# A streaming encoder layer on eight cores: weights handed over as contiguous pieces for the conversion to bf16

## Chip, cores and metric

The kernel runs on the 8 cores of one Trainium2 chip; each core works on one of the 8 prompt streams and two of the 16 sample streams, and all hold all weights. There is no traffic between cores. The metric is the device time of the slowest core in microseconds (us). Lay-out work on the host, ahead of the launch, is not part of it.

## What is computed

One layer, in float32 on the host's side, in bf16 with float32 sums on the chip:

```
x = x + 1/2 * post1(SwiGLU_1(pre1(x)))
h = pre2(x); [q|k|v|u|gv|ga|gb] = h @ w_in
  A: sliding-window attention (window 128), sinks, relative bias
  B: gated MLP over chunks of 128 positions, W_s per channel group
m = sigmoid(ga) * (A @ w_branch_attn) + sigmoid(gb) * (B @ w_branch_gmlp)
x = x + post2(m @ w_out)
x = x + 1/2 * post3(SwiGLU_2(pre3(x)))
```

The pre and post norms are RMS norms. d_model is 1024, d_ff 2816, w_in has 5376 columns; a core has 4096 prompt rows and 32 sample rows. Weights come as float32.

## The kernel before

**Weights.** All weights of the layer are cut into 99 pieces of 128 x 2048 elements (list PIECES): 33 for each of the two FFNs (11 of the gate and 11 of the up matrix in turn, then 11 of the down matrix) and 33 for the mixer between them (kv, q, gv, u, ga and gb in turn, ba and bg in turn, o). At the start POOL issues a DMA from DRAM to DRAM for each piece (L378), which reads float32 from the weight tensor and writes bf16 into the scratch tensor wsc. A q piece takes four DMAs, as its columns come from four places. Eight such conversions may be in flight (NCONV, semaphores conv0 to conv7); POOL waits for the eighth last one before it issues the next. Each conversion is a strided picture of the source: a gate piece reads 128 x 8 runs of 256 elements, a down piece 256 runs of 1024.

**Ring.** Every phase loads its 33 pieces again from wsc into ring, which has 6 slots of 128 x 2048 bf16 in SBUF. next_piece issues such a load on SP's queue (L400), behind waits for the conversion of that piece and for the matmuls that used the slot before.

**Tiles and phases.** The rows are one sample tile S (two streams of 16 rows in 64 columns) and eight prompt tiles of 512 rows. The order is written out: F1 of S, F1 of tile 0, F1 of tile 1, M of S, M of tile 0, F2 of S, F2 of tile 0; then for each tile n from 1 to 7 M of n, F1 of n + 1, F2 of n. F1 and F2 are the FFNs, M is the mixer. Each phase needs all 33 of its pieces, and S needs them as much as a prompt tile does.

**Start.** SP issues the small loads first (L299, L300): the identity, gains, LayerNorm rows, tables, caches, gcol (three DMAs of 128 x 8 single elements) and wsTs_f (eight DMAs of 16 x 16 single elements). All share the semaphore dinit, and whoever reads one of them waits for all. POOL issues the sample rows and two tiles of x (L327), then the conversions. The first FFN of S is interrupted after its fourth piece by late_init, which makes the attention's bias tables: SP stores a table to DRAM and loads it back twice into bufE (L410, L416, each load of 128 x 16 x 128 elements in runs of 512 bytes), and PE and DVE work on it (L407 to L449).

The line L565 is the matmul of the gate and up pieces and of most of the mixer, L612 that of the down pieces, L527 the square with which a post-norm begins, L404 and L405 the first readers of small loads on DVE and ACT.

Of the kernel before, what the change touches and what calls it, by code (L numbers as in the profile page):

```python
# [15 lines left out]
D = 1024  # L16
DFF = 2816
NFC = 22
INW = 5376
# [6 lines left out]
NCONV = 8  # L26
# [98 lines left out]
def piece_list():  # L125
    pcs = []
    for f in (1, 2):
        ffn = []
        for j in range(11):
            ffn.append(("g%d" % f, j))  # L130
            ffn.append(("u%d" % f, j))
        for j in range(11):
            ffn.append(("d%d" % f, j))
        if f == 1:
            pcs += ffn
            pcs.append(("kv", 0))
            for nm in ("q", "gv", "u"):
                for j in range(4):
                    pcs.append((nm, j))
            for j in range(4):  # L140
                pcs.append(("ga", j))
                pcs.append(("gb", j))
            for j in range(4):
                pcs.append(("ba", j))
                pcs.append(("bg", j))
            for j in range(4):
                pcs.append(("o", j))
        else:
            pcs += ffn
    return pcs  # L150


PIECES = piece_list()
NPIECE = len(PIECES)


def build_program():
    nc = bass.Bass("TRN2", target_bir_lowering=False)

    def din(name, shape, dt=F32):  # L160
        return nc.dram_tensor(name, list(shape), dt, kind="ExternalInput").ap()

    def dout(name, shape, dt=F32):
# [5 lines left out]
    cv = din("cv", [2, 128, 128])  # L169
    tbl = din("tbl", [32, 16])  # L170
    gains = din("gains", [6, D])
    W = {
        "g1": din("f1g", [D, DFF]), "u1": din("f1u", [D, DFF]), "d1": din("f1d", [DFF, D]),
        "g2": din("f2g", [D, DFF]), "u2": din("f2u", [D, DFF]), "d2": din("f2d", [DFF, D]),
        "win": din("win", [D, INW]), "ba": din("wba", [D, D]), "bg": din("wbg", [D, D]), "o": din("wo", [D, D]),
    }
    sinks = din("sinks", [1, 16])
    lng = din("lng", [1, D])
    lnb = din("lnb", [1, D])
# [14 lines left out]
    wsc = nc.dram_tensor("wsc", [NPIECE, 128, 2048], BF16, kind="Internal").ap()  # L194
# [6 lines left out]
    POOL = Eng("POOL", tr)  # L201
# [3 lines left out]
    def ds(key):  # L205
        if key not in dsem:
            dsem[key] = DmaSem(key)
        return dsem[key]

    with ExitStack() as es:  # L210
        def sb(name, shape, dt):
            return es.enter_context(nc.sbuf_tensor(name, list(shape), dt))
# [5 lines left out]
        gb = sb("gb", [128, 3, D], F32)  # L218
# [116 lines left out]
        if NPT > 1:  # L335
            x_load(1)

        def conv_aps(i):
            kind, j = PIECES[i]
            dst = wsc[i]  # L340
            if kind in ("g1", "u1", "g2", "u2"):
                return [(dst.rearrange("p (kc n) -> p kc n", kc=8),
                         W[kind][:, j * 256:(j + 1) * 256].rearrange("(kc p) n -> p kc n", p=128))]
            if kind in ("d1", "d2"):
                return [(dst.rearrange("p (fc n) -> p fc n", fc=2),
                         W[kind][j * 256:(j + 1) * 256, :].rearrange("(fc p) n -> p fc n", p=128))]
            if kind in ("ba", "bg"):
                return [(dst.rearrange("p (kc n) -> p kc n", kc=8),
                         W[kind][:, j * 256:(j + 1) * 256].rearrange("(kc p) n -> p kc n", p=128))]
            if kind in ("o", "gv"):  # L350
                src = W["o"] if kind == "o" else W["win"]
                c0 = (j // 2) * 512 + (0 if kind == "o" else 2304)
                k0 = (j % 2) * 4
                return [(dst.rearrange("p (kc n) -> p kc n", kc=4),
                         src[:, c0:c0 + 512].rearrange("(kc p) n -> p kc n", p=128)[:, k0:k0 + 4, :])]
            win = W["win"]
            if kind == "q":
                res = []
                d3 = dst.rearrange("p (kc n) -> p kc n", kc=8)
                for lc in range(2):  # L360
                    c = 2 * j + lc
                    for g in range(2):
                        col = (g * 8 + c) * 64
                        res.append((d3[:, :, lc * 128 + g * 64:lc * 128 + (g + 1) * 64],
                                    win[:, col:col + 64].rearrange("(kc p) n -> p kc n", p=128)))
                return res
            base = {"kv": 1024, "u": 1280, "gv": 2304, "ga": 3328, "gb": 4352}[kind]
            c0 = base + j * 256
            return [(dst.rearrange("p (kc n) -> p kc n", kc=8),
                     win[:, c0:c0 + 256].rearrange("(kc p) n -> p kc n", p=128))]  # L370

        nconv = 0
        wsc_events = {}
        for i in range(NPIECE):
            for (d_ap, s_ap) in conv_aps(i):
                k = nconv % NCONV
                nconv += 1
                ev = POOL.emit(lambda e, d_ap=d_ap, s_ap=s_ap: e.dma_start(out=d_ap, in_=s_ap),  # L378
                               writes=[("convsem", k)], dma=ds("conv%d" % k))
                wsc_events.setdefault(i, []).append(ev)  # L380

        state = {"n": 0, "cur": None}
        PHASE_BASE = {"F1": 0, "M": 33, "F2": 66}
# [694 lines left out]
    return nc  # L1078


_CACHE = {}


# [49 lines left out]
```

How the kernel before makes its waits and increments, by code:

```python
            def run(e):  # L1064
                for it in eng_rec.items:
                    if it[0] == "w":
                        e.wait_ge(sems[it[1]], it[2])
                    else:
                        ins = it[1](e)
                        ins.then_inc(sems[it[2][0]], it[2][1])
```

## Time and profile before

| what | us |
|---|---|
| median of 3 runs | 3809.18 |
| lowest and highest run | 3805.38, 3809.29 |
| profiled execution: span of core 0, the slowest | 3841.8 |
| spans of the other seven cores in it | 3788.0 to 3831.1 |
| PE busy in that span | 3306.3 (86%) |
| ring loads (queue 1), 891 of 512 KB | 4.0 median to landing |
| conversions (queue 0), 111 DMAs | 20.9 to 80.1 median to landing, by source |

The page gives no time for the profiled execution but its span. Rows below are of core 0. Queue 0 is POOL's (software_dynamic), queue 1 SP's (hardware_dynamic); for a conversion the bytes of the queue are the bf16 bytes that are written, and twice as many are read. The share of a queue is the time that its packets took, as a share of 16 DMA engines over the stretch, so two queues can add up to more than 100%.

### The profile page before, as it was taken

The page shows a single profiled execution, that of the slowest core. Times are in us where ns is not written, and L with a number is a line of the kernel's source. Part 1 is how long each engine was busy: PE and PEld are TensorE (multiplying, and loading weights), DVE is VectorE, ACT ScalarE, POOL GpSimd, SP SyncE. Part 2 cuts the span into 40 slices and gives each one's busy share as a digit, 9 for nine tenths or more (in the row PEclk, how much of TensorE's full clock was granted, in tenths as well). Part 3 has the DMA queues.
Part 4 walks back from the last instruction along what each step waited for, and adds up shares of the span by engine and source line. Part 5 has one row for each costly group of instructions (what it writes and reads, how often), then busy time and mean ns, then how long its engine had stood idle before and what let it go on. Part 6 is the DMA issues. An engine that isn't in the chain of part 4 may idle for free.

```text
span 3841.8 us, 50824 instructions; the slowest of 8 cores (3788.0 to 3841.8 us)
## 1 busy us (share of the span) xinstructions
PE 3306.3 (86%) x17014; PEld 1538.6 (40%) x17326; DVE 1102.5 (29%) x2580; ACT 1016.3 (26%) x1638; POOL 521.9 (14%) x415
## 2 busy tenths in 40 slices
PE   0239976878989998999989998999899999999976
PEld 0124443344434443444444443444344444444433
DVE  0212223442323223322332322322332233223221
ACT  0012112422242125122432224212522243222320
POOL 1111000100031002200220022100320022001300
PEclk9759986789999999999999998899999999999988
DMA  9999999986524443444434452344344443444322
GB/s 158 152 199 198 200 208 197 148 218 189 185 78 140 140 143 121 133 147 147 139 121 143 137 181 72 120 144 147 121 133 148 143 152 110 145 143 158 96 92 103
DMA packets 244110, 562.27 MB, mean 146 GB/s; under 512 B 38944, under 2 KB 115088, under 8 KB 243856
## 3 DMA queue, kind: packets, MB, share of 16 engines
q1 hardware_dynamic: 140192, 472.97, 39.5%
q0 software_dynamic: 103664, 86.03, 15.7%
q8 instruction: 145, 2.38, 0.3%
q14 instruction: 109, 0.89, 0.1%
HBM read 593.61 MB, written 69.13 MB: 173 GB/s over the span
## 4 chain that ended last, share of the span: by engine, by line
PE 75%; issue 6%; DMA 5%; DVE 5%; ACT 4%; another core or an unknown queue 3%; POOL 1%; DVEq 0%; ACTq 0%; SPq 0%; POOLq 0%
PE ps L565 45%; PE ps L612 16%; PE ps L786 3%; PE ps L972 2%; PE ps L704 2%; DMA ring<-wsc 2%; PE ps L705 2%; PE ps L706 1%; ACT tmpB L488 1%; DMA wsc<-f1g 1%; DMA wsc<-f1d 1%; PE ps L725 1%; DMA wsc<-f1u 1%; ACT tmpB L527 1%
## 5 line engine op out<-in xcount | busy, mean ns | idle before, releaser
L565 PE MATMUL ps<-hT,ring 128*128 128x512 bf16 (+1 forms) x8532 | 1809.6, 372 | 183.1 <-DVE bufABC L600 62.3
L565 PEld LDWEIGHTS ps<-hT,ring 128*128 128x128 bf16 x8712 | 814.4, 102 | 1136.8 <-issue 331.6
L612 PE MATMUL ps<-ring,bufABC 128*128 128x512 bf16 (+1 forms) x2842 | 638.7, 383 | 35.6 <-DMA ring<-wsc 31.0
L598 ACT ACTIVATE sgt<-ps 128x512 f32<-128x512 f32 (+1 forms) x396 | 219.0, 554 | 1112.5 <-PE ps L565 860.6
L600 DVE TENSOR_TENSOR bufABC<-ps,sgt 128x512 bf16<-128x512 f32 (+1 forms) x396 | 250.2, 639 | 840.9 <-PE ps L565 719.3
L612 PEld LDWEIGHTS ps<-ring,bufABC 128*128 128x128 bf16 (+1 forms) x2904 | 285.5, 99 | 384.9 <-issue 52.7
L527 ACT ACTIVATE tmpB<-ps 128x1024 bf16<-128x1024 f32 (+1 forms) x99 | 101.4, 1024 | 1018.2 <-PE ps L612 646.4
L533 DVE TENSOR_TENSOR tmpA<-ps,gb 128x1024 f32<-128x1024 f32 (+1 forms) x51 | 62.3, 1221 | 732.5 <-PE ps L612 573.5
L540 POOL TENSOR_SCALAR tmpA<-tmpA,rstd 128x1024 f32<-128x1024 f32 x20 | 22.4, 1121 | 1697.2 <-DVE tmpA L533 1697.2
L708 ACT ACTIVATE PT<-ps 128x512 bf16<-128x512 f32 (+2 forms) x268 | 149.1, 572 | 133.8 <-PE ps L706 127.3
L510 PE MATMUL ps<-identb,hbuf 128*128 128x128 bf16 (+1 forms) x792 | 53.7, 230 | 109.2 <-ACT hbuf L496 109.0
L565 PE MATMUL ps<-bufE,ring 128*128 128x512 bf16 (+1 forms) x567 | 127.2, 370 | 7.2 <-DMA ring<-wsc 6.6
L565 PE MATMUL ps<-bufABC,ring 128*128 128x512 bf16 (+1 forms) x562 | 128.0, 369 | 5.1 <-DMA ring<-wsc 3.4
L972 PE MATMUL ps<-ring,bufD 128*128 128x512 bf16 (+1 forms) x513 | 117.8, 388 | 13.6 <-POOL bufD L959 8.9
L786 PE MATMUL ps<-ring,hT 128*128 128x512 bf16 (+1 forms) x520 | 118.0, 385 | 9.5 <-DMA ring<-wsc 9.1
L514 DVE TENSOR_TENSOR hT<-ps,gcol 128x1024 bf16<-128x1024 bf16 (+1 forms) x99 | 112.7, 1199 | 6.0 <-PE ps L510 5.9
L917 POOL TENSOR_TENSOR bufE<-stmp,bufABC 128x512 bf16<-128x512 f32 x56 | 63.6, 1156 | 334.3 <-DVE stmp L913 331.9
L488 ACT ACTIVATE tmpB<-xbuf 128x1024 bf16<-128x1024 f32 x96 | 101.2, 1054 | 18.2 <-POOL xbuf L542 6.2
L706 PE MATMUL ps<-biasHL,identb 128*128 128x512 bf16 (+1 forms) x260 | 101.7, 391 | 4.1 <-issue 4.1
L496 ACT ACTIVATE hbuf<-xbuf,rstd 128x1024 bf16<-128x1024 f32 x96 | 102.1, 1137 | 4.6 <-DVE rstd L479 4.6
L704 PE MATMUL ps<-bufABC,kT 64*128 64x512 bf16 x252 | 101.1, 401 | 0.0
L510 PEld LDWEIGHTS ps<-identb,hbuf 128*128 128x128 bf16 (+1 forms) x792 | 50.6, 104 | 115.8 <-issue 111.3
(162 smaller groups left out, 2190.1 us busy)
## 6 DMA issues: line engine op xcount, KB each, us to landing
ring<-wsc SPq DMA_DIRECT2D x891, 512.0 KB, 4.0
xbuf<-xp POOLq DMA_DIRECT2D x8, 2048.0 KB, 10.7
yp<-xbuf POOLq DMA_DIRECT2D x32, 512.0 KB, 7.2
wsc<-win POOLq DMA_DIRECT2D x17, 512.0 KB, 68.5
wsc<-f1g POOLq DMA_DIRECT2D x11, 512.0 KB, 53.5
wsc<-f1u POOLq DMA_DIRECT2D x11, 512.0 KB, 58.9
wsc<-f1d POOLq DMA_DIRECT2D x11, 512.0 KB, 64.8
wsc<-f2g POOLq DMA_DIRECT2D x11, 512.0 KB, 63.1
```

Source lines behind the costliest of these rows:

```text
L488: ACT.emit(lambda e: e.activation(out=junk[:P, :], in_=tl.xap(tt), func=AF.Square, accum_out=ssq[:P, tt:tt + 1]), reads=tl.xcells(tt), wri ...
L514: DVE.emit(lambda e: e.tensor_tensor(out=hT[:, :, tt * 128:tt * 128 + P], in0=bankbf(b).rearrange("p (c t) -> p c t", c=8)[:, :, 0:P], in1 ...
L527: ACT.emit(lambda e: e.activation(out=junk[:P, :], in_=ps[:P, tt * 1024:(tt + 1) * 1024], func=AF.Square, accum_out=ssq[:P, tt:tt + 1]), r ...
L565: ins = e.matmul(out=bank(b)[:, 0:NC], lhsT=ring[:, slot, kc * 256 + lc * 128:kc * 256 + (lc + 1) * 128], rhs=rhs_buf[:, kc, 0:NC], start= ...
L598: ACT.emit(lambda e, bg_=bg_, sp_=sp_: e.activation(out=sgt[:, sp_, 0:NC], in_=bank(bg_)[:, 0:NC], func=AF.Silu), reads=pcell(bg_), writes ...
L600: DVE.emit(lambda e, bu_=bu_, sp_=sp_, fc=fc: e.tensor_tensor(out=act[:, fc, 0:NC], in0=bank(bu_)[:, 0:NC], in1=sgt[:, sp_, 0:NC], op=ALU. ...
L612: ins = e.matmul(out=bank(b)[:P, :], lhsT=act[:, 2 * j + lc, tt * 128:tt * 128 + P], rhs=ring[:, sd_, lc * 1024 + half * 512:lc * 1024 + ( ...
L704: e.matmul(out=o, lhsT=bk["lhsT"], rhs=rhs_q, start=True, stop=False)
L706: return e.matmul(out=o, lhsT=bk["idl"], rhs=bk["bl"], start=False, stop=True)
L708: ACT.emit(lambda e: e.activation(out=PT[p0:p0 + pn, gpar, bi, :, 0:Q], in_=bank(b)[p0:p0 + pn, 0:NQ].rearrange("p (g q) -> p g q", g=4), ...
L786: ins = e.matmul(out=bank(b0 + half)[:P, :], lhsT=hT[:, kc, tt * 128:tt * 128 + P], rhs=ring[:, gvslots[2 * half + j2], kcl * 512:(kcl + 1 ...
L972: ins = e.matmul(out=bank(b)[:P, :], lhsT=mT[:, kc, tt * 128:tt * 128 + P], rhs=ring[:, s_o, kcl * 512:(kcl + 1) * 512], start=(kc == 0), ...
```

## The change

The host writes the pieces one behind the other into one tensor, wall, of 99 x 128 x 2048 float32, each in the order that wsc has. The ten weight tensors are no longer inputs. A conversion is one DMA from wall[i] to wsc[i] for each piece, q pieces too. Sizes and order of the pieces, the eight semaphores, the ring and all work behind it are untouched.

```diff
-    W = {
-        "g1": din("f1g", [D, DFF]), "u1": din("f1u", [D, DFF]), "d1": din("f1d", [DFF, D]),
...
-    }
+    wall = din("wall", [NPIECE, 128, 2048])
...
-        def conv_aps(i):
-            kind, j = PIECES[i]
-            dst = wsc[i]
-            if kind in ("g1", "u1", "g2", "u2"):
-                return [(dst.rearrange("p (kc n) -> p kc n", kc=8),
-                         W[kind][:, j * 256:(j + 1) * 256].rearrange("(kc p) n -> p kc n", p=128))]
...
         for i in range(NPIECE):
-            for (d_ap, s_ap) in conv_aps(i):
-                k = nconv % NCONV
-                nconv += 1
-                ev = POOL.emit(lambda e, d_ap=d_ap, s_ap=s_ap: e.dma_start(out=d_ap, in_=s_ap),
-                               writes=[("convsem", k)], dma=ds("conv%d" % k))
-                wsc_events.setdefault(i, []).append(ev)
+            k = nconv % NCONV
+            nconv += 1
+            ev = POOL.emit(lambda e, i=i: e.dma_start(out=wsc[i], in_=wall[i]),
+                           writes=[("convsem", k)], dma=ds("conv%d" % k))
+            wsc_events.setdefault(i, []).append(ev)
...
+def piece_rows(w, k0, nk, c0, n):
+
+    return w[k0 * 128:(k0 + nk) * 128, c0:c0 + n].reshape(nk, 128, n).transpose(1, 0, 2).reshape(128, nk * n)
+
+
+def lay_out_weights(w):
+
+    out = np.empty((NPIECE, 128, 2048), np.float32)
...
```

On POOL, at the end of F1's conversions and the start of the mixer's, before: each row is a DMA with the shape of its destination as built, rows first, the last number the elements of a contiguous run.

```order
L378 DMA wsc<-f1g 1024x1x256
L378 DMA wsc<-f1u 1024x1x256
L378 DMA wsc<-f1d 256x1x1024 x11
L378 DMA wsc<-win 1024x1x256
L378 DMA wsc<-win 1024x1x64 x16
L378 DMA wsc<-win 512x1x512 x4
L378 DMA wsc<-win 1024x1x256 x12
L378 DMA wsc<-wba 1024x1x256
```

POOL from its first DMA on, with the change:

```order
L328 DMA xsb<-xs 16x1024
L329 DMA xsb<-xs 16x1024
L323 DMA xbuf<-xp 128x4x1024 x2
L339 DMA wsc<-wall 16x16384 x99
L604 DMA nks<-kvst 16x128
L606 DMA nvs<-kvst 16x128
```

The 111 conversions of five shapes have become 99 of one shape, 16 rows of 16384 elements, in the same place between the loads of x and the first stores.

On SP, the small loads at the start, before; they are issued from the first microsecond on, while POOL issues x and the first conversions:

```order
L299 DMA gcol<-gains 128x8x1 x3
L300 DMA lngb<-lng 128x1024
L300 DMA lnbb<-lnb 128x1024
L300 DMA bsb<-bsd 128x512
L300 DMA esink<-sinks 128x16
L300 DMA bufD<-tbl 32x16
L300 DMA bufD<-ohd 32x384
L300 DMA bufD<-jd 128x192
L300 DMA bufD<-wsd 128x4x128
L300 DMA bufD<-ck 128x2x128
L300 DMA bufD<-cv 128x2x128
L299 DMA wsTs_f<-wsd 16x16x1 x8
```

The end of the same list on SP and what is queued behind it, with the change:

```order
L295 DMA wsTs_f<-wsd 16x16x1 x8
L361 DMA ring<-wsc 128x2048 x4
L371 DMA tsc<-bufD 16x384
L377 DMA bufE<-tsc 128x16x128 x2
L361 DMA ring<-wsc 128x2048 x887
```

Nothing on SP moved: both programs have these rows in this order (ahead of gcol stand identf, 128x128, and gb, 128x3x1024). Only the waits ahead of the first loads of the four q pieces went from four semaphores to one.

## Rows read from the trace of the kernel before

**Rows 1.** The page, 40 equal slices of the span: PE and DMA busy in tenths.

```profile
PE   0239976878989998999989998999899999999976
...
DMA  9999999986524443444434452344344443444322
```

**Rows 2.** POOL's conversions by source: count, ns min/median/max, first and last start (us).

```profile
L378 POOL DMA_DIRECT2D wsc<-f1g x11: 837/837/1594, 5.6 to 126.3; - x11
...
L378 POOL DMA_DIRECT2D wsc<-f2d x11: 648/648/660, 712.4 to 765.6; - x11
```

**Rows 3.** Timeline of ACT, L527, first square of a post-norm: start, us, instruction [idle].

```profile
281.32 1.02 ACT L527 ACTIVATE tmpB<-ps 64x1024 bf16<-64x1024 f32 x1 [46.62 <-PE ps L612]
...
818.10 1.02 ACT L527 ACTIVATE tmpB<-ps 128x1024 bf16<-128x1024 f32 x1 [40.40 <-PE ps L972]
...
886.03 1.02 ACT L527 ACTIVATE tmpB<-ps 64x1024 bf16<-64x1024 f32 x1 [17.14 <-PE ps L612]
...
1005.25 1.02 ACT L527 ACTIVATE tmpB<-ps 128x1024 bf16<-128x1024 f32 x1 [36.42 <-PE ps L612]
```

**Rows 4.** Waits, 0 to 300 us: total us, times, longest.

```profile
POOL wsc L378 <- DMA wsc<-f1g: 100.0, 11, 22.0
...
ACT L405 <- DMA wsTs_f<-wsd: 76.5, 1, 76.5
DVE identb L404 <- DMA wsTs_f<-wsd: 74.3, 1, 74.3
...
PE ps L419 <- DMA bufE<-tsc: 58.9, 2, 35.8
```

**Rows 5.** Timeline of SP's queue, 0 to 300 us: start, us taken to issue.

```profile
1.98 22.58 SPq L299 DMA_DIRECT2D gcol<-gains  x3
...
44.86 21.66 SPq L299 DMA_DIRECT2D wsTs_f<-wsd  x8
```

**Rows 6.** DMA queues, 15 to 25 us: packets, MB, share of 16 engines.

```profile
q0 software_dynamic: 769, 3.08, 93.6%
q1 hardware_dynamic: 769, 0.00, 4.3%
```

**Rows 7.** DMA queues, 757 to 795 us.

```profile
q0 software_dynamic: 1291, 2.49, 55.2%
q1 hardware_dynamic: 1293, 4.71, 46.6%
```

**Rows 8.** DMA queues, 27 to 66 us.

```profile
q0 software_dynamic: 5335, 2.81, 69.0%
q1 hardware_dynamic: 5114, 2.01, 44.2%
```

**Rows 9.** DMA queues, 715 to 750 us (queue 1 has no packet in it).

```profile
q0 software_dynamic: 5464, 3.76, 107.0%
```

**Rows 10.** DMA queues, 0 to 27 us.

```profile
q1 hardware_dynamic: 1572, 1.64, 34.6%
```

**Rows 11.** DMA queues, 850 to 865 us (queue 0 has no packet in it).

```profile
q1 hardware_dynamic: 1283, 4.66, 89.9%
```

**Rows 12.** Timeline of PE in F1 of S: late_init's matmuls.

```profile
90.00 1.46 PE L407 MATMUL ps<-bufD 32*16 32x384 f32 x2
127.26 6.69 PE L419 MATMUL ps<-bufE,bufD 128*128 128x512 f32 x8 [35.80 <-DMA bufE<-tsc]
157.09 5.44 PE L419 MATMUL ps<-bufE,bufD 128*128 128x512 f32 x8 [23.14 <-DMA bufE<-tsc]
...
171.79 1.09 PE L441 MATMUL ps<-identf,bufD 128*128 128x128 f32 x4 [8.68 <-DVE bufD L439]
```

**Rows 13.** Chain of waits, 525 to 1010 us: start, us, what.

```profile
528.33 13.87 DMA ring<-wsc
...
604.68 11.71 DMA ring<-wsc
618.24 13.29 DMA ring<-wsc
...
651.47 9.27 DMA ring<-wsc
```

**Rows 14.** Windows (PE, PEld, DVE, ACT, POOL busy; PEclk, DMA share, GB/s).

```profile
350.00:400.00 50.00, 49.74 (x252) 23.66 (x256) 7.29 (x8) 2.90 (x5) 4.18 (x5) 1.00 1.08 207
```

More of the change, by code:

```diff
@@ L171, in build_program @@
     gains = din("gains", [6, D])
-    W = {
-        "g1": din("f1g", [D, DFF]), "u1": din("f1u", [D, DFF]), "d1": din("f1d", [DFF, D]),
-        "g2": din("f2g", [D, DFF]), "u2": din("f2u", [D, DFF]), "d2": din("f2d", [DFF, D]),
-        "win": din("win", [D, INW]), "ba": din("wba", [D, D]), "bg": din("wbg", [D, D]), "o": din("wo", [D, D]),
-    }
+    wall = din("wall", [NPIECE, 128, 2048])
     sinks = din("sinks", [1, 16])
@@ L336, in build_program @@
             x_load(1)
-        def conv_aps(i):
-            kind, j = PIECES[i]
-            dst = wsc[i]
-            if kind in ("g1", "u1", "g2", "u2"):
-                return [(dst.rearrange("p (kc n) -> p kc n", kc=8),
-                         W[kind][:, j * 256:(j + 1) * 256].rearrange("(kc p) n -> p kc n", p=128))]
[L344 to L370, printed above, removed]
         nconv = 0
@@ L1078, in build_program @@
     return nc
+def piece_rows(w, k0, nk, c0, n):
+    return w[k0 * 128:(k0 + nk) * 128, c0:c0 + n].reshape(nk, 128, n).transpose(1, 0, 2).reshape(128, nk * n)
+def lay_out_weights(w):
+    out = np.empty((NPIECE, 128, 2048), np.float32)
+    base = {"kv": 1024, "u": 1280, "ga": 3328, "gb": 4352}
+    for i, (kind, j) in enumerate(PIECES):
+        if kind in ("g1", "u1", "g2", "u2", "ba", "bg"):
+            out[i] = piece_rows(w[kind], 0, 8, j * 256, 256)
+        elif kind in ("d1", "d2"):
+            out[i] = piece_rows(w[kind], 2 * j, 2, 0, D)
+        elif kind == "o":
+            out[i] = piece_rows(w["o"], (j % 2) * 4, 4, (j // 2) * 512, 512)
+        elif kind == "gv":
+            out[i] = piece_rows(w["win"], (j % 2) * 4, 4, 2304 + (j // 2) * 512, 512)
+        elif kind == "q":
+            cols = [(g * 8 + 2 * j + lc) * 64 + d for lc in range(2) for g in range(2) for d in range(64)]
+            out[i] = piece_rows(w["win"][:, cols], 0, 8, 0, 256)
+        else:
+            out[i] = piece_rows(w["win"], 0, 8, base[kind] + j * 256, 256)
+    return out
 _CACHE = {}
@@ L1104 @@
         "tbl": f(rel_bias_table), "gains": f(norm_gains[0]),
-        "f1g": f(ffn1_w_gate[0]), "f1u": f(ffn1_w_up[0]), "f1d": f(ffn1_w_down[0]),
-        "f2g": f(ffn2_w_gate[0]), "f2u": f(ffn2_w_up[0]), "f2d": f(ffn2_w_down[0]),
-        "win": f(w_in[0]), "wba": f(w_branch_attn[0]), "wbg": f(w_branch_gmlp[0]), "wo": f(w_out[0]),
+        "wall": lay_out_weights({
+            "g1": f(ffn1_w_gate[0]), "u1": f(ffn1_w_up[0]), "d1": f(ffn1_w_down[0]),
+            "g2": f(ffn2_w_gate[0]), "u2": f(ffn2_w_up[0]), "d2": f(ffn2_w_down[0]),
+            "win": f(w_in[0]), "ba": f(w_branch_attn[0]), "bg": f(w_branch_gmlp[0]), "o": f(w_out[0])}),
         "sinks": f(attn_sinks[0]).reshape(1, 16), "lng": f(gmlp_ln_g[0]).reshape(1, D), "lnb": f(gmlp_ln_b[0]).reshape(1, D),
```

## The prediction, made blind

> **What bounds the kernel now.** I read the forty slices of the page first [rows 1]: PE is nearly idle for three slices of 96 us and mostly busy from the fourth on, while the DMA engines are at 90% or more in the first eight slices, at 80% in the ninth, and at 20 to 60% behind it. So there are two kernels in one: about 800 us in which the DMA engines are the bound, and 2,800 us in which PE is. The change touches the conversions alone, so only the first part can move. The conversions are issued from 5.6 us to 765.6 us [rows 2], and the marks at which a tile leaves a phase (the square of the post-norm) stand at 281, 818, 886 and 1,005 us [rows 3]: the last is the first FFN pair's end for tile 0, behind which everything is as in later tiles.
>
> Next, what is waited for in the first 300 us [rows 4]: POOL, between conversions, for earlier conversions; and DVE's cast of the identity (74 us) and ACT's first instruction (77 us) for the last of the small loads at the start. All small loads share one semaphore, so the cast, the transposes and every matmul need the last of them, wsTs_f. SP issues these loads in order, and needs 22.6 us to get rid of three gcol loads and 21.7 us for the eight wsTs_f loads [rows 5]: it is the queue ahead of them that is slow.
>
> Then how two DMA queues share the engines, since that is what a longer run changes. Between 15 and 25 us queue 0 (POOL's) moves 4 KB pieces of x and queue 1 (SP's) the 4-byte pieces of gcol: 769 packets of each, though one kind takes 93.6% of the engines' time and the other 4.3% [rows 6]. Between 757 and 795 us queue 0 has conversions of d2 (2 KB written) and queue 1 ring loads (4 KB): 1,291 and 1,293 [rows 7]. Between 27 and 66 us it is 5,335 and 5,114 [rows 8]. Where both queues have work, then, they take turns, one packet each, whatever its length. And a packet is one contiguous run of the instruction: the d2 conversions have 256 rows of 1,024 elements.
>
> Last, the rate. A conversion reads 1.05 MB and writes 0.52 MB in DRAM; the queue's row counts what is written. Conversions almost alone, mostly with 1 KB read runs: 3.76 MB written in 35 us [rows 9], so 11.28 MB of DRAM traffic, 322 GB/s. Those of d2, with 4 KB read runs, beside ring loads: (3 x 2.49 + 4.71) MB in 38 us [rows 7], 320 GB/s. Four times the run length moved no more bytes.
>
> **What the change does, part by part.** The rewritten sources have the same bytes, so ring loads, matmuls and tiles stay as they are. 111 POOL instructions become 99 (the four q pieces had four DMAs each). POOL's own time is nothing: it waits between conversions in both. For a q piece SP waits on one semaphore instead of four; no instruction moves past another on SP.
>
> What counts is the shape that the order shows: a conversion is now 16 rows of 16,384 elements, one row for each DMA engine, not 128 rows of 2,048. If a packet is still one run, it reads 64 KB and writes 32 KB, and one such packet goes by between two packets of queue 1.
>
> Step 1, the small loads. Their shapes give 128 + 384 + 3,072 + 5 x 128 + 64 + 512 + 512 + 2,048 = 7,360 packets, of which 1,572 are done by 27 us [rows 10], when the 4 MB of x ahead of the conversions are through. 5,788 are left, 362 for each engine. The conversions have 99 packets for each engine. With turns of one packet, 99 of the 362 get through before the conversions end. So nothing starts until all 99 pieces are converted; now they end before 77 us, each behind a packet of 512 B.
>
> Step 2, the time of the conversions. By the nearest rows, 1.573 MB at 320 GB/s is 4.9 us a piece [rows 7, 9]; 99 pieces take 485 us. The lower bound is the ring loads alone, 4.66 MB read in 15 us or 311 GB/s [rows 11], with writes for nothing: 1.05 MB in 3.4 us, 334 us in all. I take 4.9, since the same operation with two run lengths gave the same bytes. So conversions end at 27 + 485 = 512 us, and with an estimated 15 us for the 263 small packets left over (now 5,114 / 16 = 320 for each engine take 39 us beside conversions [rows 8]) work starts at 527 us; at the lower bound at 376.
>
> Step 3, what is left then, without conversions beside it. FFN 1 of the sample tile: FFN 2 of the same tile takes 886 - 818 = 68 us [rows 3]. It also has the set-up of biases: PE's pieces of that stand from 90 to 172 us [rows 12], 82 us, of which 59 are two waits for bufE loads [rows 4]; without a conversion before each of their packets I estimate 10 us for the two, so 33. Together 101 us. The rest, from the mark at 281 to that at 1,005, is 724 us now; on the chain of waits stand four waits for ring loads of 13.9, 11.7, 13.3 and 9.3 us [rows 13], 48 together, of which 7 stay. So 683. PE-bound tiles gain nothing, as PE is full there with conversions beside it [rows 14].
>
> Sum: 527 + 101 + 683 = 1,311 us against 1,005, so 306 us longer. At the lower bound 155 us. The profiled execution is one of the slowest core, with a span of 3,841.8 us, 33 above the median of 3,809; its first 1,005 us are the ones that I change, so I put the difference on the median: 3,809 + 306 = 4,115 us.
>
> Where the cover was: before, conversions hid beside full PE phases, 240 us of the first FFN for tiles 0 and 1. Now they stand ahead of all work and those phases leave the DMA engines at half load. To be no slower, work would have to start at 1,005 - 784 = 221 us, so a piece would have to take 1.8 us, twice as fast as the fastest row.
>
> **Two rules beside the rows.** The trace shows strict turns of one packet [rows 6 to 8]. The Trainium skill (DMA: Bandwidth & Descriptors, Queues, rings and completion order) says that an engine drains a whole packet from a ring, typically 9 to 17 descriptors, before it switches. In the trace the records of both queues come out one to one, which speaks against more than one a turn here. The result of such a rule is the first rival. The same page (Why small descriptors are slow) gives each packet a fixed overhead, which speaks for long runs; the two rates of 322 and 320 GB/s do not show it.
>
> **The rivals.** *Turns of several small packets.* If queue 1 moved, say, 13 packets a turn, the 362 need 28 turns, 137 us, and work starts at 164. FFN 1 of the sample tile then needs 4,096 packets of bufE and 33 x 128 of the ring, 20 turns each; 40 turns of 4.9 us and 55 us of ring time bring its mark to 415 instead of 281. With 57 us more in the next two phases and 41 us less later it ends 150 us late: 3,960 us. Against it: the equal counts.
>
> *The long run is cut into packets of 4 KB.* Then turns are as for d2, 0.31 us for a conversion's packet. The 362 and the 256 of bufE take 192 us, the 33 ring loads 4.2 us each (9.0 of 0.524 MB in 38 us [rows 7]), 139 us: the mark at 281 moves to 358, and tiles 0 and 1 lose 21 and 17 us since 4.2 us a load is too slow for PE. About 105 us late: 3,915 us. For it: the trace holds no conversion's packet over 2 KB written. It is not what the instruction says.
>
> *Faster.* If turns go by bytes for long runs, queue 1 is not held up; and if long runs cut the writes' cost so that the traffic of the first 803 us, 257 MB at 320 GB/s, goes at 347 (the ring loads alone, 311 GB/s at 89.9% of the engines' time [rows 11]), it ends 63 us sooner, of which PE's full phases let some 50 through: 3,760 us. It decides where a queue-1 packet waits for less than it does now. For it: the ring loads' rate. Against it: 4 bytes waited for 4 KB, at any cost.
>
> *The change does nothing*: same bytes, same rate, and turns that come out as before: 3,809 us.
>
> **How the numbers follow.** My forecast has a chance of 0.60, with 3,965 to 4,180 as its own range: from 3.4 us a piece to 5.5, a tenth above the row. Turns of several packets 0.12, cut runs 0.10, faster 0.11, no change 0.04, still slower than 4,180 0.03. The range of 8 in 10 runs from 3,870 to 4,180 and leaves out faster, no change and the tail. 0.2%, 7.6 us, is about what can be told from no change: faster 0.11, same 0.04, slower 0.85.
>
> **What would show it.** Right: the cast of the identity waits some 500 us for wsTs_f; PE has nothing to do for the first five slices, then runs through; all 99 conversions are issued by about 500 us; queue 0 has 16 packets of 32 KB a conversion; until about 510 us the two queues' packet counts agree; ring loads then land in some 4 us, and the marks from tile 0 on keep their distances of 118 to 122 us. Wrong: packets of 4 KB written (step 1 falls by its turns), queue 1 with many times the packets of queue 0, or conversions at under 3.4 us (step 2).

## The result, and the profile after

The changed kernel is slower: 4146.24 us median of 5 runs against 3809.18 us. Now and then an execution of any of these kernels is held back on one die by several per cent, so all times, ratios and ranges from here on are of the other executions, which for the changed kernel took 4127.42, 4135.44 and 4146.24. Their ratio to the kernel before is 1.0844 with a 95% interval of 1.081 to 1.0879. The forecast was 4,115 us, with a range of 3,870 to 4,180. The profiled execution took 4135.44 us; its slowest core is core 5, with a span of 4133.9.

The page of the changed kernel: the forty slices (here 103 us each), and two of the costliest groups (busy, mean ns | idle time before, and what ended it).

```profile
PE   0000049978969899989998999899999999999977
...
DMA  9999964444264344434443444344434442444323
...
L365 DVE CAST identb<-identf 128x128 bf16<-128x128 f32 x1 | 0.2, 227 | 514.2 <-DMA wsTs_f<-wsd 514.2
...
L366 ACT ACT_TABLE_LOAD x1 | 1.3, 1283 | 516.4 <-DMA wsTs_f<-wsd 516.4
```

Against [rows 1]: PE does nothing at all for five slices, where it was thinly used for three, and the DMA engines, which were full for eight slices, are full for five and then mostly at 20 to 60%. The part that the DMA engines bound got shorter and the program longer, since nothing lies beside that part any more. L365 and L366 are L404 and L405 of before: the cast that waited 74.3 us [rows 4] waits 514.2.

SP's timeline, 0 to 560 us (start, us taken to issue), shows where the small loads sat:

```profile
1.98 23.65 SPq L295 DMA_DIRECT2D gcol<-gains  x3
25.67 145.97 SPq L296 DMA_DIRECT2D lngb<-lng  x1
...
276.40 110.99 SPq L296 DMA_DIRECT2D bufD<-ck  x1
...
429.05 84.45 SPq L295 DMA_DIRECT2D wsTs_f<-wsd  x8
513.61 2.59 SPq L361 DMA_DIRECT2D ring<-wsc  x4
```

gcol goes as in [rows 5], since x is beside it in both. The load behind it, one instruction, takes SP 146 us, and wsTs_f 84.5 instead of 21.7. The DMA queues say why, 100 to 400 us (the first line counts the packets of all queues by size; then packets, MB, share of 16 engines):

```profile
DMA packets 3900, 33.13 MB, mean 110 GB/s; under 512 B 2596, under 2 KB 2596, under 8 KB 2925
...
q0 software_dynamic: 1949, 31.92, 95.0%
q1 hardware_dynamic: 1950, 1.20, 3.8%
```

One to one, as in [rows 6 to 8], with the time 95 to 4. 3900 - 2925 = 975 packets are of 8 KB or more; 31.92 MB over them is 32.7 KB, so they are whole rows of 16,384 bf16 elements, 16 for each of 61 conversions. The other 974 of queue 0 are small ones that I had not counted; they come up below. The packets by their start times show the turns themselves. At 200.687 us queue 1 moves 4 bytes, at 200.690 queue 0 its 4 bytes, at 200.709 queue 1 again 4 bytes, at 200.715 queue 0 a row of 32,768 bytes; and at no moment from 100 to 400 us are the two counts more than 10 apart, over 16 engines.

What followed, by ACT's first square of each post-norm, core 5 (L488; L527 before):

```profile
619.75 1.02 ACT L488 ACTIVATE tmpB<-ps 64x1024 bf16<-64x1024 f32 x1 [15.80 <-PE ps L573]
...
954.39 1.02 ACT L488 ACTIVATE tmpB<-ps 64x1024 bf16<-64x1024 f32 x1 [18.33 <-PE ps L933]
...
1136.55 1.02 ACT L488 ACTIVATE tmpB<-ps 128x1024 bf16<-128x1024 f32 x1 [40.17 <-PE ps L933]
...
1321.02 1.02 ACT L488 ACTIVATE tmpB<-ps 128x1024 bf16<-128x1024 f32 x1 [36.42 <-PE ps L573]
```

The first mark is 338 us later than on core 0 of before, the last 316 [rows 3]. From there to its span's end core 5 needs 4133.9 - 1321.0 = 2,813 us; core 0 of before needed 3841.8 - 1005.3 = 2,837. These 24 us are not the change's: cores 0 and 1 of before stand apart (2,837 and 2,833 us, at mean granted clocks of 0.930 and 0.926), the other six need 2,803 to 2,807, and all eight with the change 2,801 to 2,813. The whole loss lies ahead of the first mark, and 23 us of it come back by the last.

### The profile page after: what moved, and what is told of

It reads as the page before. It is cut to its first block, busy times and chain, and to the rows that moved or that the text cites. A ratio compares the mean times of both kernels' runs of the same rounds, so it can differ in the third digit from the quotient of the medians.

```text
span 4133.9 us, 51100 instructions; the slowest of 8 cores (4103.7 to 4133.9 us)
## 1 busy us (share of the span) xinstructions
PE 3285.5 (79%) x17326; PEld 1529.2 (37%) x17326; DVE 1102.1 (27%) x2580; ACT 1016.0 (25%) x1638; POOL 481.5 (12%) x403
## 4 chain that ended last, share of the span: by engine, by line
PE 70%; SPq 12%; issue 5%; DVE 5%; ACT 4%; DMA 1%; POOL 1%; DVEq 0%; ACTq 0%; POOLq 0%
PE ps L526 41%; PE ps L573 15%; SPq L296 10%; PE ps L747 3%; SPq L295 3%; PE ps L933 2%; PE ps L666 2%; PE ps L665 2%; ACT tmpB L449 2%; PE ps L667 1%; PE ps L686 1%; DMA ring<-wsc 1%; PE ps L471 1%; PE ps L535 1%; ACT tmpB L488 1%
## 5 line engine op out<-in xcount | busy, mean ns | idle before, releaser
L488 ACT ACTIVATE tmpB<-ps 128x1024 bf16<-128x1024 f32 (+1 forms) x99 | 101.4, 1024 | 967.4 <-PE ps L573 614.6
L365 DVE CAST identb<-identf 128x128 bf16<-128x128 f32 x1 | 0.2, 227 | 514.2 <-DMA wsTs_f<-wsd 514.2
L457 ACT ACTIVATE hbuf<-xbuf,rstd 128x1024 bf16<-128x1024 f32 x96 | 102.1, 1137 | 4.6 <-DVE rstd L440 4.6
## 6 DMA issues: line engine op xcount, KB each, us to landing
gb<-gains SPq DMA_DIRECT2D x1, 1536.0 KB, 15.1
```

The costliest lines, as they stand in the source:

```text
L488: ACT.emit(lambda e: e.activation(out=junk[:P, :], in_=ps[:P, tt * 1024:(tt + 1) * 1024], func=AF.Square, accum_out=ssq[:P, tt:tt + 1]), r ...
```

## The experiments

**Theory.** Each engine gives the two queues one packet in turn, whatever the length; so what counts is how many packets of SP's queue stand against how many of the conversions'. **First rival**: the loss is the late small loads (their 4-byte packets), nothing else. **Second rival**: the new source lay-out or the long run makes conversions themselves slower. Marks named below are ACT's first square, as above.

**Length of the run alone.** Three kernels keep the host's lay-out and the 99 conversions, and leave a gap behind every run, so that a run is what it would be without merging: 8 KB read and 4 KB written, 4 and 2 KB, 1 KB and 512 B. The diff is that of the first; the others have 256 rows of 1,088 elements, of which 1,024 are read, and 1,024 rows of 320, of which 256 are read.

```diff
-    wall = din("wall", [NPIECE, 128, 2048])
+    wall = din("wall", [NPIECE, 128, 2112])
...
-            ev = POOL.emit(lambda e, i=i: e.dma_start(out=wsc[i], in_=wall[i]),
+            ev = POOL.emit(lambda e, i=i: e.dma_start(out=wsc[i], in_=wall[i][:, 0:2048]),
```

> The changed kernel, but each row of a piece is padded by 64 elements in the host's tensor, so that a conversion keeps 128 rows: 8 KB read and 4 KB written per packet, 8 packets an engine instead of 1. Theory (one packet of each queue by turns, 320 GB/s of DRAM traffic): a conversion's packet lasts 0.61 us, the 362 small packets of an engine need 222 us, so DVE's cast of the identity runs at about 250 us instead of 514; the conversions still end near 545 us, and the sample tile's first post-norm stands at about 575 us (620 in the changed kernel, 281 before); time about 4090 us. Rival (the cost is that of 64 KB packets alone, and 4 KB ones share fairly): the first post-norm near 281 us, 3810 us.

> The same with 256 rows of 1024 elements a conversion: 4 KB read and 2 KB written per packet, as the down pieces have it in the kernel before. Theory of turns: a conversion's packet lasts 0.31 us, the cast of the identity at about 140 us, the sample tile's first post-norm at about 385 us, tiles 0 and 1 lose some 20 us each because a ring load takes 4.2 us beside conversions; about 3930 us. Rival (only the length of the source's runs in DRAM counts, long runs are good): not slower than 3810 us.

> The same with 1024 rows of 256 elements: 1 KB read and 512 bytes written per packet, as most pieces have it in the kernel before, but from the host's pieces. Theory of turns: the new layout on the host is harmless by itself, all of the loss comes from the packets' length; the cast of the identity at about 77 us, the sample tile's first post-norm at 260 to 285 us, 3790 to 3810 us. Rival (the place of the pieces in DRAM, 16 engines reading in step from one block, is part of the loss): conversions slower than 4.9 us a piece when alone, and over 3850 us.

| written per packet | median time, us | ratio, 95% interval | cast waits, us | first mark, us |
|---|---|---|---|---|
| 32 KB (the change) | 4135.44 | 1.081 to 1.0879 | 514.2 | 619.75 |
| 4 KB | 4086.35 | 1.0715 to 1.0757 | 240.7 | 570.22 |
| 2 KB | 3953.69 | 1.0365 to 1.0406 | 150.5 | 409.49 |
| 512 B | 3837.70 | 1.007 to 1.0108 | 72.3 | 302.35 |
| mostly 512 B (before) | 3809.18 | | 74.3 | 281.32 |

A ratio is to executions of the kernel before that were made with it. The time falls with the length of the packet while the bytes and the host's order of them stay, which speaks against the second rival; only some 10 us of the last row may be the lay-out's own, as the end of this section says. The turns are to be seen in each. DMA queues, 100 to 200 us, of the 4 KB kernel, then of the 2 KB kernel, 60 to 130 us:

```profile
q0 software_dynamic: 2867, 10.44, 90.7%
q1 hardware_dynamic: 2846, 1.21, 9.0%
```

```profile
q0 software_dynamic: 3102, 5.99, 76.3%
q1 hardware_dynamic: 3100, 1.99, 22.1%
```

And the rate: 3 x 10.44 MB in 100 us is 313 GB/s beside 12 of queue 1, with 4 KB written; the change, 3 x 31.92 in 300 us, 319 GB/s. Sixty-four times the run length of 1 KB [rows 9] moved no more bytes per second, and no fewer. A 4 KB kernel's turn lasts 100 us / (2867 / 16) = 0.56 us; the small loads that each engine still had to move at 27 us, 362 by my count, need 203 at that, and the cast came 214 us after 27.

The last row of the three was missed by some 28 us; that is taken up at the end.

**The small loads out of the way.** POOL waits for all small loads before the first conversion.

```diff
+        POOL.wait_ev(Ev("dinit", dinit.count))
         for i in range(NPIECE):
```

> The changed kernel with one wait more: POOL issues the first conversion when all small loads have landed. Theory (queue 1 gets one packet for each 64 KB packet, whatever it carries): small loads done by about 45 us, conversions then take 485 us and end near 530; but the first ring loads need 8 turns of 4.9 us each and the two loads of the bias tables 256 turns an engine, more than the conversions have, so the sample tile's first post-norm stands at 600 to 620 us all the same, about 4130 us. Rival (only the lock of the small loads costs time): the sample tile runs beside the conversions, first post-norm before 400 us, under 3950 us.

Measured: 4104.70, 4105.82 and 4142.51 us, ratio 1.082 (1.0748 to 1.0891), first mark 596.59. The waits, 0 to 600 us (total, times, longest):

```profile
PE ps L381 <- DMA bufE<-tsc: 374.3, 2, 329.7
...
DVE identb L366 <- DMA wsTs_f<-wsd: 40.7, 1, 40.7
```

The cast is 474 us earlier and the mark 23. This fells the first rival: with the small loads gone, the next packets of the same queue wait. A load of bufE has 2,048 runs of 512 B, 128 for each engine, and waits 330 us.

**Fewer small packets.** The host lays out gcol and wsTs_f as well, so that they load in 160 runs and not in 5,120; once with the conversions of the change, once with those of before.

```diff
-        for i3 in range(3):
-            init_load(gcol[:, i3, :], gains[2 * i3, :].rearrange("(kc p) -> p kc", p=128), ...)
+        init_load(gcol[:].rearrange("p i k -> p (i k)"), gct, ...)
...
-            for g in range(4):
-                init_load(wsTs_f[half:half + 16, g, :], wsd[g, 0:16, 0:16].rearrange("i j -> j i"), ...)
+            init_load(wsTs_f[half:half + 16, :, :].rearrange("p g i -> p (g i)"), wst, ...)
```

> The changed kernel with the same two small inputs laid out by the host: about 2,400 small packets, 150 for each engine, and not 7,360. Theory (one packet a turn): 98 of the 150 are through at 27 us, as before, the other 52 wait for one 4.9 us record each, so the cast comes at 27 + 52 x 4.9 = 282 us and not at 514. But the first weight loads stand in the same turns, one 4.9 us record for each of their packets, until the conversions end at about 512; so the first mark stays at 590 to 600 us (619.75 in the changed kernel) and the time at about 4,120. Rival (the late small loads are the whole loss, and weights flow once they are in): mark at 282 + 104 = 386 us, time about 3,915.

> The kernel before, with one thing changed: the gains (gcol) and the spatial weights (wsTs_f), which it loads as 4-byte elements, come from the host laid out, so that the small loads are about 2,400 packets and not 7,360. The conversions are those of before. Theory (a queue's turn is one packet, so what the small loads cost is their number of packets): the cast to identb, which came at about 74 us, comes at 30 to 45 us; the conversions then bound the first FFN (33 pieces in 220 us), so of those 30 to 45 us some 25 reach the end: 3,785 us, first post-norm mark at about 255 us (281 on core 0 of before). Rival (the conversions alone set the first FFN): cast early, mark and time as before, 3,809.

With the conversions of the change: ratio 1.0788 (1.0716 to 1.086), 4108.17 and 4129.99 us; mark at 602.82, as the theory has it and not at 386. But the cast waited 199.1 us, not 282: the price of a turn was wrong. DMA queues of this kernel, 27 to 201 us:

```profile
q0 software_dynamic: 1564, 20.16, 98.1%
q1 hardware_dynamic: 1565, 0.86, 2.5%
```

Of the 20.16 MB some 1.81 are still x (4.33 MB in all, 2.52 moved by 27 us), 440 packets of 4 KB. The rest, 18.35 MB, is 35 conversions, which have 560 rows; but 1,124 packets are left for them, twice as many. What the others are shows over whole programs. Queue 0's rows, whole span, of the changed kernel, of the 4 KB, the 2 KB and the 512 B kernel:

```profile
q0 software_dynamic: 12384, 86.03, 13.5%
```

```profile
q0 software_dynamic: 23472, 86.03, 13.2%
```

```profile
q0 software_dynamic: 36144, 86.03, 13.4%
```

```profile
q0 software_dynamic: 112176, 86.03, 16.6%
```

Between neighbours lie 11,088, 12,672 and 76,032 packets, over 99 pieces 112, 128 and 768, just the difference of the rows: 16, 128, 256 and 1,024. But if the change has 975 large packets among 1,949 for 61 pieces, a piece has 32: its 16 rows and 16 more, one for each engine at each DMA. The kernel in which POOL waits first says the same of queue 1. DMA queues, 0 to 45 us:

```profile
q1 hardware_dynamic: 7728, 3.65, 44.2%
q0 software_dynamic: 1120, 4.33, 29.3%
```

7,728 is 7,360 and 16 for each of 23 loads. Over the whole span of the changed kernel it comes out to the packet:

```profile
q1 hardware_dynamic: 140192, 472.97, 35.2%
```

The shapes give 891 x 128 + 2 x 2,048 + 16 + 7,360 = 125,520 runs, and the rest is 14,672, 16 for each of the 917 loads (891 of the ring, 2 of bufE, 1 of tsc, 23 small ones). These small packets take turns like all others: so two packets of queue 1, not one, go by for each conversion, one in 2.45 us on average. That gives the cast of this kernel too. Its small loads are 2,400 + 15 x 16 = 2,640 packets, of which 1,107 are through at 27 us; 96 are left for each engine, some 28 of them beside x, and the other 68 at 2.45 us are 167 us of the 172 that the cast came after 27. The 128 runs of bufE and their own small packet are 129 turns, 316 us of the 330 measured in the kernel before this. The small packets of queue 0 are of 4 bytes each in the trace (2,416 over the span). What they carry it doesn't say; that they stand one per engine and DMA fits a completion notice, which is only argued.

With the conversions of before: ratio 0.9989 (0.9973 to 1.0005). The cast waited 44.3 us instead of 74.3, yet the first mark is at 279.91 (core 1; before, core 1 at 271.70 and core 0 at 281.32). Here my expectation fell and its rival held: in the kernel before the first FFN waits for its own conversions. SP's queue waits, 0 to 300 us, of this kernel:

```profile
SPq L1066 <- DMA wsc<-f1d: 64.1, 11, 7.2
...
SPq L1066 <- DMA wsc<-f1g: 24.2, 3, 13.5
...
SPq L1066 <- DMA wsc<-f1u: 16.0, 3, 6.8
```

Together that is 104.3 us. Before it was 50.9 on core 0 and 18.8 on core 1, all for f1d, so the 30 us that the cast gave, and more, went there.

**The first FFN without conversions.** A kernel meant to beat both: its 33 pieces of F1 of S go straight from contiguous float32 into ring slots, POOL's queue converting on the way, and SP stores each slot to wsc for later tiles; the other 66 pieces follow in runs of 512 B. The small inputs are laid out as above, which alone was worth nothing.

```diff
+            if state.get("direct"):
+                POOL.emit(lambda e: e.dma_start(out=ring[:, slot, :], in_=wfirst[i]),
+                          writes=[("ring", slot)], dma=ds("first%d" % slot))
+                k = i % NCONV
+                ev = SP.emit(lambda e: e.dma_start(out=wsc[i], in_=ring[:, slot, :]),
+                             reads=[("ring", slot)], writes=[("stsem", k)], dma=ds("store%d" % k))
...
+            for i in range(33, NPIECE):
+                k = i % NCONV
+                ev = POOL.emit(lambda e, i=i: e.dma_start(out=wsc[i].rearrange("p (c n) -> (p c) n", n=256),
+                                                          in_=wall[i - 33][:, 0:256]), ...)
```

> A kernel meant to beat both. The 33 pieces of the first FFN of the first tile are not converted in DRAM first: GpSimd's queue loads each as one contiguous f32 block straight into its ring slot, converting on the way, and SyncE stores the bf16 slot to DRAM for the later tiles. The other 66 pieces are converted in DRAM in the background after these, in 1,024 rows each with 512 written bytes, as in the run of 512 B. The small loads are laid out by the host. Theory: the cast at 30 to 45 us; 33 loads at about the 4.9 us a piece that the conversions of 1.573 MB took (these move 1.573 MB too, and store 0.524 MB again) end at about 210 us; first mark at 215 to 245 us (281 on core 0 of before), time 3,735 to 3,775. Rival (a converting load into SBUF takes 8 us or more a piece, or the mixer's weights come late because their conversions start only after the direct loads): mark at 300 or later, or the second mark over 140 us behind the first; 3,830.

Measured: ratio 0.9931 (0.99 to 0.9961), 3780.09 to 3812.89 us, median of these 3789.88: faster than before, by 26 us (0.0069 x 3,818, the median of the kernel before beside it) and not by the 35 to 75 expected. The first mark is right, 238.91; the cast waited 54.4, not 30 to 45. From 145 to 215 us the direct loads and the stores of the slots take turns:

```profile
q0 software_dynamic: 2070, 7.54, 73.7%
q1 hardware_dynamic: 2076, 7.59, 28.6%
```

That is 70 / 14.4 = 4.9 us a piece (7.54 MB of 0.524), the price of the conversions, store included. Behind it the lead shrinks from 42 us at the first mark to 33 at the last (972.25 on core 7 against 1005.25 on core 0): the second phase takes 129 us, where it took 118; what holds it was not taken apart.

**The 28 us of the 512 B kernel.** In it SP's queue waits 78.1 us for conversions in the first 310 us, where before it waited 50.9 for f1d. The down pieces had 256 rows before and 1,024 there, so a kernel with the lay-out of the host and the run lengths of before was run.

```diff
+def run_of(i):
+    return {"d1": 1024, "d2": 1024, "gv": 512, "o": 512}.get(PIECES[i][0], 256)
...
+            n = run_of(i)
+            src = walls[n][sum(run_of(h) == n for h in range(i))][:, 0:n]
+            ev = POOL.emit(lambda e, i=i, n=n, src=src: e.dma_start(out=wsc[i].rearrange("p (c n) -> (p c) n", n=n), in_=src),
```

> The host's lay-out of the changed kernel, but with the run lengths of the kernel before: rows of 1,024 elements for the down pieces (2 KB written), 512 for gv and o, 256 for all others (q too, where before had 64). All 1,024-row pieces of the run of 512 B stay, so only 22 down and 8 other pieces differ from that run. Theory (a turn is one packet, so only the number of packets counts, and the down pieces with their 256 rows were what kept the first FFN's conversions ahead of SP's loads): first mark 275 to 285 us (302 in the run of 512 B), time 3,800 to 3,815, as before. Rival (it is the host's lay-out itself, its gaps between rows or one tensor, that costs the 28 us): first mark at about 302, time about 3,838.

It took 3825.88 and 3839.56 us, too few for an interval, and both above the theory's 3,815; the kernel before beside it had a median of 3811.35. First marks are at 290.25, 290.54 and 294.61 (cores 3, 0 and 7), between the two expectations; the same cores of the 512 B kernel have 302.35, 298.02 and 298.42. So the run lengths of the down, gv and o pieces are some 4 to 12 us of it at that mark. Another 8 to 12 us there (the same three cores of before have 282.73, 281.32 and 282.58) stay open: the gaps between the runs and the place of the weights in DRAM differ from before in both kernels, and no run here takes these apart.

## Why the prediction was right, and where its sizes were off

**The bound.** As forecast, only the first part moved: what follows the last mark shown takes 2,801 to 2,813 us on all cores, as on six of the eight before.

**Step 1, turns and their effect.** Right in kind and in result: strict turns, 32 KB packets, nothing starts until the last conversion. The size was off by half, as each conversion lets two packets of queue 1 by and not one, and the count was short by the loads' own small packets: 7,728 - 1,572 = 6,156 were left, 385 for each engine and not 362. 198 of them go by in 99 conversions, not 99, which still isn't 385. So the result stood, and with some luck: in the kernel with 165 in all for each engine the cast came at 199 us. What is left over took less than forecast: the first reader started at 514 to 516 us and not 527. DMA queues of the changed kernel, 500 to 505 and 510 to 515 us, the turn from one to the other:

```profile
q0 software_dynamic: 35, 0.56, 84.8%
q1 hardware_dynamic: 38, 0.02, 3.0%
```

```profile
q1 hardware_dynamic: 1612, 0.18, 25.3%
```

At 1,612 in 5 us the 187 left for each engine are 9 us of work, not the 15 that I had estimated for 263.

**Step 2, the rate.** Right. POOL's conversions of the changed kernel (count; ns min/median/max; first and last start):

```profile
L339 POOL DMA_DIRECT2D wsc<-wall x99: 486/486/537, 5.5 to 479.6; - x99
```

The ninth is issued at 34.87 us, the 99th at 479.62, so 444.75 us for 90 pieces, 4.94 us a piece in place of 4.9. The lower bound of 3.4 us, writes for nothing, was not approached. The Trainium skill (DMA: Bandwidth & Descriptors, Why small descriptors are slow) gives each packet a fixed overhead. Between 1 KB and 64 KB read, the rates here, 322 and 319 GB/s, show none that reaches the time.

**Step 3, what is left.** F1 of S without conversions took 619.75 - 516 = 104 us, where 101 were forecast, and the bufE waits 17.5 us, where 10 were. The rest from the first mark to the last took 701 us, not 683, and this is the step that was mis-sized. I had taken 41 of 48 us of ring waits as given back. It was 23: 18.5 in M of S (633.70 - 521.93 = 111.8 us on core 0 of before; 93.3 now), 2.2 in M of tile 0 (184.4, now 182.2), 2.7 in F2 of S. Two things were overlooked. In M of S ring waits remain when no conversion is left. From the chain of waits, 861 to 954 us, of the changed kernel (start, us, what):

```profile
867.53 6.83 DMA ring<-wsc
...
937.89 7.18 DMA ring<-wsc
```

By line the ring's share of the chain there is 15.1% of 93 us, 14 us, where it was 34.7% of 112 us, 39 us. And M of tile 0 did not follow its waits at all. Windows of before, 634 to 818 on core 0 and 634 to 805 on core 3, and after, 954 to 1137 and the mixer of tile 1, 1321 to 1490 (PE, PEld, DVE, ACT, POOL busy; PEclk, DMA share, GB/s):

```profile
634.00:818.00 184.00, 164.47 (x793) 72.31 (x810) 70.79 (x173) 57.12 (x86) 17.58 (x26) 0.87 1.05 172
```

```profile
634.00:805.00 171.00, 149.72 (x809) 67.68 (x810) 70.72 (x173) 57.12 (x86) 17.52 (x26) 0.98 1.07 173
```

```profile
954.00:1137.00 183.00, 166.07 (x814) 72.70 (x813) 70.78 (x173) 57.77 (x87) 0.00 (x0) 0.87 0.30 100
1321.00:1490.00 169.00, 156.09 (x873) 71.66 (x872) 62.79 (x159) 68.90 (x105) 40.90 (x29) 0.98 0.38 128
```

The DMA share fell from full to 0.30, and the 184 us stayed. The granted clock is 0.87 in both stretches, and PE has 164 to 166 us of work in it; the mixer of a later tile, at 0.98, takes 169 us for all. Core 3 of before settles which of the two counts: beside the same full DMA engines (1.07) its granted clock was 0.98, PE had 150 us of work, and its M of tile 0 took 171 us (634.11 to 805.22). So PE at a clock that is, in the mean, between its two levels of 1.2 and 2.4 GHz holds this phase on core 0 of before and core 5 of after, and not the ring. What precedes it is M of S, with PE busy 55 of 93 us at 0.61 (core 5); but core 3 of before came out of an M of S at 0.59 (522 to 634 us), so that phase alone doesn't decide the clock, and what does stays open.

**The sum.** 514 to 516 and not 527 (-12), 104 and not 101 (+3), 701 and not 683 (+18): 1,321 and not 1,311, so the sum is nearer than its terms, as the first offsets more than half of the other two. The measured difference of the medians, 4135.44 - 3809.18 = 326 us, is above the 316 of the marks; the changed kernel's executions alone spread over 19 us, and the difference of the fastest is 4127.42 - 3805.38 = 322.

**The rivals.** *Turns of several packets*: equal counts, such as 1949 and 1950, could also come from equal batches, but the order of the packets at 200.687 us, and counts that are never more than 10 apart over 16 engines, show turns of one. The Trainium skill's section Queues, rings and completion order on the same page would give turns of several; no run here shows more than one. *Cut runs*: the size count shows 975 packets of 32.7 KB. Built by itself, as d2's packets (4 KB read, 2 KB written) for all pieces, this case gave 3,954 us, where I had worked out 3,915 (its terms, 77, 21 and 17 us, add up to 115 late and not the 105 that I wrote). *Faster*: fell with the rate. *Nothing*: fell with the turns.

## What to carry to other kernels

Where two DMA queues share engines, count packets, not bytes: while both have work, each packet of one waits for one packet of the other, however long, so a queue with n packets on an engine waits n times the other's packet. A background transfer that work has to get past should have short runs, or stand behind the foreground's loads, as 66 of the 99 pieces did in the one kernel that was faster; before lengthening a run, look whether the rate in the trace depends on run length at all (here it did not, from 1 KB to 64 KB). And removing the first victim of such a queue (the small loads) shows only who stands behind it.

## What the runs showed of the hardware that I had not expected

- Each DMA has, besides its runs, one small packet (4 bytes, on POOL's queue) for each of the 16 engines, and it takes a turn: 32 packets for 16 rows, 7,728 for 7,360 runs in 23 loads.
- A copy of 128 x 2048 elements that is contiguous on both sides is built as 16 rows of 16,384 and runs as 16 packets of 32.7 KB; the same copy with a gap behind each row runs as 128 shorter packets, 112 more turns for the other queue, which was worth some 40 to 50 us (ratios 1.0844 and 1.0736, medians 4,135 and 4,086).
- A converting load from DRAM into SBUF, with its bf16 result stored beside it, took 4.9 us for a piece, as long as the conversion from DRAM to DRAM.
